# A closing pass over one quarter of x: transposes in two operand types, and 4096 times their difference added

## The edit

When all eight pieces have been added, SyncE copies the last 512 columns of XR's second tile within SBUF to a new tile XLAST (256 KB, seen as fp32r) and the identity to IDR (64 KB, fp32r). TensorE then transposes the four 128x128 blocks of that quarter twice: from XR with the fp32 identity into one PSUM bank, from XLAST with the fp32r identity into another. VectorE copies the first bank to SBUF, subtracts it from the second, and adds 4096 times the difference to that quarter of XR. SyncE waits for this addition before it issues the first of the eight writes of the output.

```diff
--- before.py
+++ after.py
@@ -516,6 +516,8 @@
     SG = [sb(f"SG{i}", [128, 512], where=ph) for i in range(2)]
     GPF = sb("GPF", [128, D], where=ph)
     RL = nc.alloc_sbuf_tensor_at("RL", [128, 1024], F32, offset=ph_at + 4096 + 16384)
+    IDR = sb("IDR", [128, 128], F32R, where=ph)
+    XLAST = sb("XLAST", [128, 512], F32R, where=ph)
     hidden_at = [ph_at + 12288]
     HT = [sb(f"HT{i}", [128, 2, 256], where=hidden_at) for i in range(2)]
     RSP, RROW = sb("RSP", [128, 2, 128], where=hidden_at), sb("RROW", [128, 256], where=hidden_at)
@@ -702,6 +704,10 @@
             if d == dma_of("up2.1.0", 12):
                 q.wait_ge(S("x_added"), PN["mix1"]["added"] + 8)
                 gains("norm_mlp_post", 1, GPF, "mlp1_gain_loaded")
+        q.wait_ge(S("x_added"), PN["mlp1"]["added"] + 8)
+        e.dma_start(XLAST[:, :].bitcast(F32), XR[:, 1, 1536:2048]).then_inc(S("last_copied"), 16)
+        e.dma_start(IDR[:, :].bitcast(F32), ID[:, :]).then_inc(S("last_copied"), 16)
+        q.wait_ge(S("difference_added"), 1)
         for t in range(2):
             for c in range(4):
                 q.wait_ge(S("x_added"), PN["mlp1"]["added"] + 4 * t + c + 1)
@@ -2342,6 +2348,11 @@
         unit("wo1.0", None, (), (), to_acc(0, True, "wo0.0"))
         fed_mpre1 = post("mix1", "wo1.1", "wo0.1", "mpre1")
         ffn2(1, fed_mpre1, "mlp1", None)
+        q.wait_ge(S("last_turned"), 1)
+        then(own(e.tensor_copy(JK[:, 0:512], PS[:, 0, :])))
+        then(own(e.tensor_tensor(JK[:, 512:1024], PS[:, 2, :], JK[:, 0:512], ALU.subtract)))
+        e.scalar_tensor_tensor(out=XR[:, 1, 1536:2048], in0=JK[:, 512:1024], scalar=4096.0, in1=XR[:, 1, 1536:2048], op0=ALU.mult,
+                               op1=ALU.add).then_inc(S("difference_added"), 1)
 
     def gpsimd(e):
         q = Queue(e)
@@ -3152,6 +3163,12 @@
         unit("wo1.0")
         unit("wo1.1", last_mid=lambda: next(nf_mpre1))
         ffn2(1, nf_mpre1, None)
+        q.wait_ge(S("last_copied"), 32)
+        for c in range(4):
+            e.transpose(PS[:, 0, 128 * c:128 * c + 128], XR[:, 1, 1536 + 128 * c:1664 + 128 * c], ID[:, :])
+        for c in range(4):
+            ins = e.transpose(PS[:, 2, 128 * c:128 * c + 128].bitcast(F32R), XLAST[:, 128 * c:128 * c + 128], IDR[:, :])
+        ins.then_inc(S("last_turned"), 1)
 
     with nc.Block() as block:
         @block.sync
```

## The computation

```python
def rmsnorm(x, g):
    xf = x.astype(jnp.float32)
    y = xf * lax.rsqrt(jnp.mean(xf * xf, axis=-1, keepdims=True) + RMS_EPS)
    return (y * g.astype(jnp.float32)).astype(x.dtype)

def squared_relu_mlp(h, w_up, w_down):
    return jnp.square(jax.nn.relu(h @ w_up)) @ w_down

def second_block(x, ...):
    h = x
    for layer in range(DEPTH_2):                      # 2
        hn = rmsnorm(h, norm_mix_pre[layer])
        mix = ...                                     # gmlp_shortconv_mixer, then dilated_attention_mixer
        h = h + rmsnorm(mix, norm_mix_post[layer])
        f = squared_relu_mlp(rmsnorm(h, norm_mlp_pre[layer]), w_up[layer], w_down[layer])
        h = h + rmsnorm(f, norm_mlp_post[layer])
    return h
```

## Baseline

| | before |
|---|---|
| median of 3 executions | 3203.66 us (3203.37 to 3205.64) |
| time of the profiled execution | 3204.51 us |
| its span, first to last instruction | 3202.6 us |
| PE busy | 3177.2 us (99%) |
| DVE busy | 1894.0 us (59%) |
| ACT busy | 1506.8 us (47%) |
| granted TensorE clock, mean | 0.999 |
| HBM read, written | 588.60 MB, 2.12 MB |

### Its profile

The page is one execution under the profiler, slowest core; times in us unless marked ns, Lnnn a source line. Parts: engine busy times, 40 slices in busy tenths (PEclk is TensorE's granted clock), DMA queues, the critical chain, the costliest instruction groups (busy, mean ns, idle before and its releaser), DMA issues.

```text
span 3202.6 us, 41009 instructions
## 1 busy us (share of the span) xinstructions
PE 3177.2 (99%) x16948; PEld 2653.4 (83%) x16948; DVE 1894.0 (59%) x2085; ACT 1506.8 (47%) x1872; POOL 90.7 (3%) x85
## 2 busy tenths in 40 slices
PE   9999999999999999999999999999999999999998
PEld 6778888888888888888888888888888888888887
DVE  7686555455555645665555555665556655555556
ACT  6665544434444544454444444455344544444443
POOL 1230000000000000000000000000000000000000
PEclk9999999999999999999999999999999999999999
DMA  6364555555565555656666566645555566666664
GB/s 219 118 184 152 185 190 188 193 191 190 188 193 187 195 181 189 215 172 190 191 193 187 185 198 186 212 168 172 168 163 197 184 189 193 187 194 191 186 189 158
DMA packets 214613, 593.37 MB, mean 185 GB/s; under 512 B 12523, under 2 KB 17948, under 8 KB 213916
## 3 DMA queue, kind: packets, MB, share of 16 engines
q1 hardware_dynamic: 214428, 590.77, 57.8%
HBM read 588.60 MB, written 2.12 MB: 184 GB/s over the span
## 4 chain that ended last, share of the span: by engine, by line
PE 95%; DVE 2%; ACT 1%; issue 0%; DMA 0%; POOL 0%; SPq 0%; DVEq 0%; ACTq 0%; POOLq 0%
PE PS L2527 71%; PE PS L2591 13%; PE PS L2594 7%; PE PS L2634 1%; DVE LO L1431 1%; PE PS L2642 0%; ACT HI L734 0%; DMA RAW<-in_w_in 0%; PE PS L3066 0%; DMA RAW<-in_w_out 0%; PE PS L2744 0%; DVE XR L2087 0%; PE PS L2551 0%; PE PS L2725 0%; PE PS L3095 0%
## 5 line engine op out<-in xcount | busy, mean ns | idle before, releaser
L1431 DVE TENSOR_TENSOR LO<-RAW,HI 128x1024 fp32r<-128x1024 f32 (+1 forms) x1104 | 1343.1, 1223 | 1102.1 <-ACT HI L734 1095.0
L734 ACT ACTIVATE HI<-RAW 128x1024 fp32r<-128x1024 f32 (+1 forms) x1104 | 1151.8, 1051 | 1188.9 <-PE PS L2527 926.7
L2527 PE MATMUL PS<-HI,KPA 128*128 128x512 f32 x3520 | 985.6, 394 | 6.4 <-ACT KPA L800 3.2
L2527 PE MATMUL PS<-HI,KPB 128*128 128x512 f32 x3392 | 921.6, 390 | 0.0
L2527 PEld LDWEIGHTS PS<-HI,KPA 128*128 128x128 f32 x3520 | 651.2, 188 | 147.0 <-issue 6.2
L2527 PEld LDWEIGHTS PS<-HI,KPB 128*128 128x128 f32 x3392 | 632.8, 188 | 129.1 <-DVE ACC L2023 0.2
L2527 PE MATMUL PS<-LO,KPA 128*128 128x512 f32 x1760 | 547.5, 391 | 1.1 <-DVE LO L1431 1.0
L2527 PE MATMUL PS<-LO,KPB 128*128 128x512 f32 x1696 | 523.4, 389 | 0.0
L2591 PE MATMUL PS<-KPA,HI 128*128 128x512 f32 x1792 | 449.0, 392 | 0.0
L2527 PEld LDWEIGHTS PS<-LO,KPA 128*128 128x128 f32 x1760 | 330.4, 188 | 73.3 <-DVE LO L1431 3.2
L2527 PEld LDWEIGHTS PS<-LO,KPB 128*128 128x128 f32 x1696 | 318.3, 188 | 66.6
(11 more groups left out here) (308 smaller groups left out, 1244.1 us busy)
## 6 DMA issues: line engine op xcount, KB each, us to landing
RAW<-in_w_up SPq DMA_DIRECT2D x128, 1024.0 KB, 5.5
RAW<-in_w_down SPq DMA_DIRECT2D x128, 1024.0 KB, 5.6
RAW<-in_w_qkv SPq DMA_DIRECT2D x48, 1024.0 KB, 5.4
RAW<-in_w_ff_gate SPq DMA_DIRECT2D x88, 512.0 KB, 3.8
RAW<-in_w_ff_up SPq DMA_DIRECT2D x88, 512.0 KB, 4.7
RAW<-in_w_ff_down SPq DMA_DIRECT2D x44, 1024.0 KB, 5.6
RAW<-in_w_in_ab SPq DMA_DIRECT2D x40, 1024.0 KB, 5.0
RAW<-in_w_in SPq DMA_DIRECT2D x16, 1024.0 KB, 5.2
```

Of the source, the lines that this page charges most:

```text
L734: e.activation(HI[plan.slot[s]][:, 0:w], RAW[:, d % NRAW, j, 0:w], ACT.Copy).then_inc(S("hi_made"), 1)
L1431: e.tensor_tensor(LO[h][:, 0:w], RAW[:, d % NRAW, j, 0:w], HI[h][:, 0:w].bitcast(F32), ALU.subtract).then_inc(S("lo_made"), 1)
L2527: ins = e.matmul(PS[:, b + j, 0:cw], l, r[h][:, 512 * j:512 * j + cw], start=(i == 0 and part == 0), stop=(last and part == 2))
```

## Expected

The end was taken as bound by VectorE's last additions to x, then the output writes. The added terms sum to 14.4 us in place of 3.1, +11.3 on 3203.7: 3215.0 us, between 3212.3 and 3218.0.

## On the chip

The edit hardly moved the run time (+0.3%).

The changed kernel takes 3213.76 us (median of 6 executions, 3213.32 to 3214.22), against 3203.65 us before (3203.37 to 3205.64). The ratio is 1.003, with an interval of 1.002 to 1.004: slower by 10.1 us. The forecast was 3215.0 us, between 3212.3 and 3218.0. The profiled execution took 3213.5 us.

A forecast was written before the change was run, and what follows sets the result against it.

The forecast's parts named there:

- VectorE's three operations: Behind the transposes at the kernel's end: copy, subtraction and addition of 0.69, 0.68 and 0.75 us, 2.2 us with steps between.
- The two copies: Behind the last addition, into XLAST and IDR: one issue of about 0.4 us, 2.6 us to landing, 3.0 us.
- The transposes: Eight on TensorE after the copies: 0.15 us each, 0.27 alone; 1.4 us allowed with TensorE idle before.
- The eight writes: Output at the end, 2.1 MB issued only then: 5.5 us transfer at 370 to 390 GB/s plus 2.3, 7.8 us.
- The rival named ahead: At the end: copies 1.5 us, transposes and VectorE 3, writes 5; +6.4 us, 3210.0; held unlikely, within 0.2% given 0.03.

## Looking back

### Why the prediction was right

**The cause.** The kernel is 10.1 us slower because everything added stands behind the last addition to x, the point from which the end is set. In the traces the time from that addition to the end grew from 3.1 to 14.2 us, by 11.1. Of these, 6.4 us are the added serial chain (copies, transposes, VectorE's three operations), and 4.7 us are the writes of the output, which had run beside the additions and now all follow the chain. Two runs bear the parts out. With the wait for the last addition alone, and no added work, the kernel took 3208.23 us against 3203.41, with 7.7 us behind the addition. With the whole chain but seven of the eight writes let go early, it took 3209.91 us, with 9.5 us behind the addition.

**Term by term.** The prediction summed 14.4 us for this stretch, and 14.2 were measured. The mechanism was right; that the sum came so close is in part luck, since the copies were put 0.3 us too high and the transposes 0.2 too low.

- The two copies were put at 3.0 us, an issue and the landing time of the output's writes. TensorE started 2.66 us after the addition. The issue of XLAST's copy and the 2.03 us landing of IDR's, issued behind it, make up the wait; XLAST's own 256 KB landed in 2.4 us, where the output's writes had a median of 2.6, and it was not the last. With VectorE making both copies the start came after 0.65 us, and the kernel took 3211.61 us. The Trainium skill, page "DMA: Bandwidth & Descriptors", section "Anatomy of one DMA — SWDGE (gpsimd) path", gives about 2.0 us fixed plus the bytes over 436 GB/s for DMAs issued by another engine, GpSimd. By that figure the 64 KB copy would take an estimated 2.15 us and the 256 KB one 2.6, close to the 2.03 and 2.4 measured here.
- The transposes were put at 1.4 us, from transposes at the full clock with an allowance for the pause. They took 1.62. The granted clock stood at 0.50 through them, 1.2 GHz, behind an idle stretch of 9.12 us: the fp32 four took 1.12 us, where four at a granted clock of 1.00 had taken 0.60, and the fp32r four added 0.48. The Trainium skill, page "TensorE: Matmul & The Clock Gate", section "What's actually happening", says that "the default state is throttled, and activity releases the throttle"; by the granted clock of these rows the trace agrees.
- VectorE's three operations were put at 2.2 us and took 2.14, at 0.69 us each with 0.03 between them.
- The eight writes were put at 7.8 us: 5.5 of transfer at the rate seen before, and 2.3 around it. They took 7.76, but the split was another: data flowed for about 6.0 us (3204.7 to 3210.7), with 1.8 around it. The 370 to 390 GB/s of the sum left out two of nine steady slices, of 314 and 328; the nine have a mean of 367. The two errors of 0.5 us cancelled.

**Where the forecast of the whole was off.** It said +11.3 us and 3215.0; the first comparison gave +10.1 and 3213.76. The tail's growth of 11.1 explains all but 0.2 us of the forecast. The rest is not in the added work. In the first pair of traces the changed kernel reached the last addition 2.0 us sooner, though the program ahead of it is the same, and that lead was there after 28 us: 1.17 us from an early weight transfer that landed in 7.25 us in place of 8.42, and 0.95 from TensorE, whose granted clock stood at 0.5 for 3.4 us in both traces, but only in the kernel before during multiplications on the chain (six took 3.01 us, the next six at full clock 1.40). Both move without a change of code. The unchanged kernel, profiled twice, reached the last addition at 3199.50 and 3198.62 us, the second time with no half clock in its first 28 us; the changed kernel, profiled twice, at 3197.52 and 3199.35 us. Timed again against the kernel before, the change cost 11.8 us (3214.81 against 3203.02). So the two comparisons, 10.1 and 11.8, lie on both sides of the tail's 11.1, and the intervals of both hold it. The scatter is traced only in part: of the 1.8 us between the two traces of the changed kernel, 0.8 are there in that landing (7.25 against 8.05 us), and the rest was not traced to one place. Why the clock falls at one point in one execution and not in another is open.

**The rival named ahead**, that fast copies, a short chain and faster writes would keep the cost at 6.4 us, did not come about: none of the terms was short by more than 0.4 us, and the writes queued together moved at about the rate seen beside the additions (means of 373 and 367 GB/s in their full slices).

### What to carry to other kernels

Find the last event behind which nothing overlaps, and price an addition there in full: a sum of durations of like operations from the same profile came within 0.2 us of 14.2 here, with no term off by more than 0.4. Count what the new order takes from overlap as a term of its own: one wait ahead of the first of eight writes cost 4.6 us with no work added at all, and that cost went away when the seven pieces that the chain does not touch were written early. The two copies within SBUF, of 256 and 64 KB, kept TensorE waiting for 2.66 us by DMA and for 0.65 us on VectorE. When two traces of nearly one program differ ahead of the change, compare their chains from the start before giving the change a credit or a debit.

### What the runs showed of the hardware

- The issue of a 256 KB write on SyncE's queue took 0.33 us where the writes were spaced by the additions, and a median of 0.50 us with eight back to back (0.36 to 0.65, and 4.49 us from the first to the end of the last). It didn't set the end, since data flowed for about 6 us.
- With the last of seven output writes still moving, the two copies within SBUF kept TensorE waiting for 2.88 us, in place of 2.66 with nothing else in flight.
- TensorE's granted clock fell to half for 3.4 us (in one trace for twice as long) in the first 23 us of four of seven traces, and not at all there in the other three.
- The landing of one early weight transfer, issued at 3.7 us in every trace, took from 7.25 to 9.03 us from one execution to another, and the ends of the last addition spread from 3197.5 to 3201.5 us. Executions of the unchanged kernel spread over 3202.3 to 3205.8 us. Against this, a cost of 5 to 11 us is read more surely from the tail of one trace than from a few medians.
